# Dealing an expert's slots over groups of four partitions instead of filling them in order

## The edit

The numbers of the slots over the partitions are the same in both halves now. Inside each half, position 32a + 4b + r holds slot 32a + b + 8r, with a from 0 to 1, b from 0 to 7 and r from 0 to 3. So slots 0, 1, 2, ... 7 lie in partitions 0, 4, 8, ... 28, the next eight in 1, 5, 9, ... 29, and slots 32 and up begin at partition 32 in the same way. With one order for both halves, the reversed copy of the hidden rows is left out, and all four products of `rows_out` read `hT`.

```diff
-        hT_rev = sg
...
-            tie(pool.iota(slot_no[:, 0:CAP], [[1, CAP]], base=0, channel_multiplier=0, allow_small_or_imprecise_dtypes=True))
-            tie(pool.iota(slot_no[:, CAP:2 * CAP], [[-1, CAP]], base=CAP - 1, channel_multiplier=0, allow_small_or_imprecise_dtypes=True))
+            tie(pool.iota(slot_no[:].rearrange("p (x r) -> p x r", r=4), [[0, 2], [32, 2], [1, 8], [8, 4]], base=0, channel_multiplier=0,
+                          allow_small_or_imprecise_dtypes=True))
...
-                            rows = hT[ab] if n == ab else hT_rev[ab]
-                            last = pe.matmul(bank[6 + ab][64 * n:64 * n + 64, :], rows[:, 64 * f:64 * f + 64],
+                            last = pe.matmul(bank[6 + ab][64 * n:64 * n + 64, :], hT[ab][:, 64 * f:64 * f + 64],
                                              w2s[s][:, f, n * 512:(n + 1) * 512], start=f == 0, stop=f == 1)
...
-                    h = bank[5][:, ab * P:(ab + 1) * P]
-                    dve.tensor_copy(hT[ab][:], h)
-                    return dve.tensor_copy(hT_rev[ab][:].rearrange("p (f s) -> p f s", f=2), h.rearrange("p (f s) -> p f s", f=2)[:, :, ::-1])
+                    return dve.tensor_copy(hT[ab][:], bank[5][:, ab * P:(ab + 1) * P])
```

## The computation

```python
grp = jnp.argmax(g_logits, axis=-1)                    # top-1 of 4 groups
topv, topi = lax.top_k(sel, TOP_K_IN_GROUP)            # top-2 of its 8 experts
gates = (jax.nn.one_hot(grp, N_GROUPS)[:, :, None] * gate_in[:, None, :] * p_grp[:, :, None])
...
h = jax.nn.silu(jnp.einsum('nd,edf->nef', xt, w1)) * jnp.einsum('nd,edf->nef', xt, w3) * gates[..., None]
out = jnp.einsum('nef,efd->nd', h, w2)                 # D = 1024, 32 experts of width 256
```

## Where the time went without the edit

| what | value |
|---|---|
| time, median of 3 runs | 1157.53 us (1155.2 to 1157.68) |
| span of the profiled execution | 1155.4 us |
| TensorE (PE) busy | 1032.5 us, 89% of the span |
| VectorE (DVE) busy | 423.3 us, 37% |
| hardware DMA queue q1: weights and other plain transfers | 263.64 MB, 61.3% of 16 engines |
| software DMA queue q0: indirect fetches and scatters | 17.85 MB, 4.1% of 16 engines |
| chain that ended last | PE 65%, DMA 24% (expert weights 22%), DVE 6% |

### One profiled run, no edit

The page is one execution under the profiler, slowest core; times in us unless marked ns, Lnnn a source line. Parts: engine busy times, 40 slices in busy tenths (PEclk is TensorE's granted clock), DMA queues, the critical chain, the costliest instruction groups (busy, mean ns, idle before and its releaser), DMA issues.

```text
span 1155.4 us, 20558 instructions
## 1 busy us (share of the span) xinstructions
PE 1032.5 (89%) x8711; PEld 800.2 (69%) x8711; DVE 423.3 (37%) x969; ACT 311.4 (27%) x723; POOL 192.5 (17%) x191
## 2 busy tenths in 40 slices
PE   6999999999999899778877699999998999778785
PEld 6999988965898665444443499999997655444442
DVE  5242465247327311111103856545347221101016
ACT  6245344247214112111112521221232212111110
POOL 7344213130000222122110000000001222121110
PEclk9999999979899999899889889999999999888898
DMA  7423122420636999999996723243677999999975
GB/s 225 96 92 98 39 67 69 113 94 2 228 154 270 352 414 416 417 417 417 416 415 244 182 56 101 65 110 117 213 151 300 414 417 416 417 418 416 416 317 215
DMA packets 115013, 282.83 MB, mean 245 GB/s; under 512 B 23102, under 2 KB 70250, under 8 KB 98504
## 3 DMA queue, kind: packets, MB, share of 16 engines
q1 hardware_dynamic: 105192, 263.64, 61.3%
q0 software_dynamic: 9728, 17.85, 4.1%
HBM read 270.55 MB, written 27.02 MB: 258 GB/s over the span
## 4 chain that ended last, share of the span: by engine, by line
PE 65%; DMA 24%; DVE 6%; ACT 2%; SPq 1%; issue 1%; POOL 1%; DVEq 0%; POOLq 0%; ACTq 0%
DMA w<-in_w_dram 22%; PE banks L995 12%; PE banks L1091 12%; PE banks L934 10%; PE banks L702 10%; PE banks L701 6%; PE banks L1007 4%; DVE H L1897 2%; PE banks L673 1%; SPq L408 1%; PE banks L895 1%; PE banks L879 1%; PE banks L862 1%; DVE H L1904 1%; DMA xr<-x_rows,gidx 1%
## 5 line engine op out<-in xcount | busy, mean ns | idle before, releaser
L995 PE MATMUL banks<-w,xgT 128*64 128x256 f32 x2048 | 256.1, 409 | 67.1 <-DMA w<-in_w_dram 65.9
L995 PEld LDWEIGHTS banks<-w,xgT 128*64 128x64 f32 x2048 | 163.1, 148 | 168.8 <-DMA w<-in_w_dram 67.7
L1819 DVE TENSOR_TENSOR hh<-banks,sg 128x128 f32<-128x128 f32 x64 | 18.6, 291 | 399.1 <-ACT sg L1358 399.1
L606 POOL DMA_INDIRECT y_rows<-ys,yidx x60 | 59.6, 994 | 354.5 <-ACT ys L1373 354.5
L1007 PE MATMUL banks<-w,hT 128*64 128x512 f32 x256 | 116.9, 598 | 0.3
L1007 PE MATMUL banks<-w,sg 128*64 128x512 f32 x256 | 116.4, 599 | 0.0
L1091 PE MATMUL banks<-xc_hi,wc_hi 128*128 128x272 f32 x384 | 110.5, 290 | 0.3 <-DVE xc_lo L1440 0.3
L1091 PE MATMUL banks<-xc_lo,wc_hi 128*128 128x272 f32 x384 | 110.4, 290 | 0.0
L1091 PE MATMUL banks<-xc_hi,wc_lo 128*128 128x272 f32 x384 | 109.2, 294 | 0.9 <-DVE wc_lo L1910 0.9
L602 POOL DMA_INDIRECT xr<-x_rows,gidx x32 | 33.6, 1049 | 404.8 <-DVE yidx L1794 394.5
L592 POOL TENSOR_TENSOR wab_lo<-wab,wab_hi 128x512 fp32r<-128x512 f32 x56 | 77.1, 1407 | 128.2 <-ACT wab_hi L1167 127.5
(11 more groups left out here) (305 smaller groups left out, 1931.3 us busy)
## 6 DMA issues: line engine op xcount, KB each, us to landing
w<-in_w_dram SPq DMA_DIRECT2D x192, 1024.0 KB, 22.4
wab<-in_w_in_ab_dram SPq DMA_DIRECT2D x13, 1024.0 KB, 5.3
wc<-in_w_in_c_dram SPq DMA_DIRECT2D x24, 512.0 KB, 5.6
yab<-y_rows SPq DMA_DIRECT2D x16, 512.0 KB, 6.8
wo<-in_w_out_ab_dram SPq DMA_DIRECT2D x4, 1024.0 KB, 6.2
x_rows<-XF SPq DMA_DIRECT2D x8, 512.0 KB, 3.2
wo<-in_w_out_c_dram SPq DMA_DIRECT2D x4, 1024.0 KB, 5.9
H<-in_x_prompt_dram SPq DMA_DIRECT2D x4, 512.0 KB, 8.4
```

The source lines that it names most:

```text
L606: pool.indirect_dma_start(y_dram[l][:, :], bass.IndirectOffsetOnAxis(ap=index.bitcast(U32), axis=0), ys[i][:, :], None, bounds_check=4 * T ...
L995: last = pe.matmul(bank[hb][64 * f:64 * f + 64, 0:2 * P].rearrange("p (w j) -> p w j", w=2), xgT[i][:, k, 64 * ab:64 * ab + 64], w13[s][:, ...
L1819: dve.tensor_tensor(hh[ab][:], bank[3 + ab][:, P:2 * P], sg[ab][:], ALU.mult).then_inc(hh_ok, 1)
```

## Expected

The prediction took the weight stream to bound the expert loops, its end set by the most laden DMA engine. From 1157.5 us it took 2 x 4 for the two layers and 0.5 for the copy: 1149 us, range 1144 to 1156.5.

## On the chip

The edit saved 0.91% of the run time.

After the change the kernel takes 1146.05 us (median of 4 runs, 1145.1 to 1147.88) beside 1156.73 us for the kernel before (4 runs, 1155.2 to 1157.68). The ratio is 0.9909, with a 95% interval of 0.9895 to 0.9922: 0.9% faster. The profiled span fell from 1155.4 to 1144.5 us.

What follows compares the result with a forecast made beforehand.

Steps and rivals of the forecast that it cites:

- The weight stream limits the expert loops: Expert loops: the stream of weights is the limit, its last transfer waiting for the most laden DMA engine.
- The crowded slots: Fetches and scatters: filled slots crowd into the first groups of partitions, loading DMA engines unevenly; the change deals them evenly.
- The size by the tail: End of layer 1's weight stream: falling DMA share over 15.6 us loses about 5.8 us of all engines together.
- three quarters of 5.8 us: Part of that loss expected back: some 4 us in layer 1 and the same in layer 0.
- The copy costs nothing but 0.2 to 0.3 us: VectorE's reversed copy, 280 ns per expert: covered by products except at each layer's last pair, 0.2 to 0.3 us exposed.
- The sum, 1157.5 - 8 - 0.5: Whole kernel: 1157.5 us less 2 x 4 for the weight streams and 0.5 for the copy, about 1149.
- The way to the other side: Each pair's fetch lands 0.1 us or more later, TensorE waits, tail stays: about 1161 us; chance of slower 0.06.

## Looking back

### Why the prediction was right, and where its sum was off

The main cause of the gain is the deal of the slots, which ended the weight streams 5.0 and 3.4 us sooner; what it does, by all that the runs show, is to even the load of the DMA engines. With the slots in order and no reversed copy the kernel took 1155.47 us, as before (1155.61 us); with the slots dealt and a second copy put back it took 1147.15 us; with both parts 1146.05 us. A deal over groups of eight partitions instead of four made it 1172.43 us.

- **The weight stream limits the expert loops, and its most laden engine sets its end.** This held. The DMA share fell from full over 15.6 us at the end of layer 1's stream before, and over about 8 us after, and the last expert's products could start 5.0 and 3.4 us earlier in their layers. TensorE's wait for the last weights, which fell from 4.53 to 0.26 us in layer 0 and from 4.75 to 1.89 us in layer 1, shows it less well: with the slots dealt and a second copy put back, the streams ended 4.5 and 4.1 us sooner than before, at waits of 4.00 and 4.21 us.
- **The crowded slots make the load uneven, through the fetches and scatters.** This held too, and a deal over groups of eight partitions instead of four shows it from the other side: the share stood near a half for some 12 us (0.62, 0.52, 0.55), and the streams grew by 6.6 and 8.1 us. For a 1 MiB transfer to 128 partitions the Trainium skill, "DMA: Bandwidth & Descriptors", section "The descriptor swizzle", gives each group of four partitions, with the group 32 further on, to one engine. That deal fits the rule: with 34 slots filled on average it fills the first four or five of every eight partitions, so mostly every second engine. No row of a trace names an engine, and no run separates the fetches from the scatters, or the engine from anything else that the same partitions share.
- **The size by the tail, three quarters of 5.8 us, some 4 us in each layer.** The streams ended 5.0 us (layer 0) and 3.4 us (layer 1) sooner, 8.4 us together against 8 in the sum. The three quarters were a choice that no row backed, and the tail was read over whole windows (up to the end of the last transfer it is 5.4 us), so the close agreement is partly luck. In layer 1 TensorE's first pair of experts took 8.81 us after and 7.13 us before, at a granted clock of 0.60 in its first microseconds; the next weights were issued later and the DMA share dipped to 0.72 for 4 us. With a second copy put back the first pair took 7.13 us, the dip was not there (0.97), and the stream was 0.8 us shorter still, 225.6 us.
- **The copy costs nothing but 0.2 to 0.3 us at the last pair of each layer.** TensorE's wait there went from 0.94 to 0.73 us, that is 0.2 us, and the runs put the copy at most near the noise (1155.47 against 1155.61 us without the deal, 1147.15 against 1146.05 us with it).
- **The sum, 1157.5 - 8 - 0.5, left out what follows the stream.** This is the step that was off: 8.5 us were forecast and 10.7 measured (9.6 beside 13 later runs of the kernel before, whose median is 1155.61 us). In the profiled execution the last expert's products ran at the full clock behind the shorter wait (3.67 us instead of 5.02 and 5.33), which with the shorter copy gave 3.3 us up to each layer's last products. That is luck, of where a slow stretch falls: TensorE ran at a granted clock of 0.56 to 0.58 two experts earlier in layer 0 and of 0.77 to 0.80 in layer 1, so it came late to these products and waited little. With a second copy put back the same products took 5.27 and 5.36 us in a kernel only 1.1 us slower. Of the 3.3 us 2.2 were given back, because the last scatter, the load of the rows and VectorE's additions ended last instead. Another 1.4 us lie ahead of the first fetch of rows; the three other kernels that were run (slots undealt, a second copy put back, groups of eight partitions) began the first expert loop at 385.2 to 385.7 us, against 386.4 before and 385.0 after, so no run ties it to the deal.
- **The way to the other side, later fetches, did not come.** The median from issue to landing of a fetch went from 8.6 to 8.4 us, and TensorE waits for one only at the start of each layer, 1.7 us before and 1.8 us after.

What stays open is why the change gave less than a count of rows says. Counted with the reference's routing by the rule of the Trainium skill, "DMA: Bandwidth & Descriptors", section "The descriptor swizzle", the heaviest engine carried 840 and 786 KB of rows in the two layers before, 628 and 614 KB after, and 988 and 1002 KB in the deal over groups of eight, with a mean of 544 KB. At a sixteenth of 417 GB/s that is, as an estimate, 8.3 and 6.8 us less for the change, and 5.8 and 8.5 us more for the other deal. The second pair was measured almost whole (6.6 and 8.1 us), the first by half to three fifths (5.0 and 3.4 us). The same count overstates the tail before the change as well: 786 KB against the mean of 544 would leave 9.5 us in layer 1, and the share shows 5.4. That rows moved before or behind the full stretch don't count is argued and was not tried. That TensorE, waiting only 0.26 us at the end of layer 0, was nearly the limit itself does not explain it, as with a second copy put back, where it waited 4.00 and 4.21 us, the streams ended only 4.5 and 4.1 us sooner.

### What to carry to other kernels

Where a long stream of weights fills all DMA engines, small indirect transfers can set its end: 17.85 MB of rows beside 263.64 MB of plain transfers cost 8 to 10 us of 1157 by lying unevenly. Read the DMA share at the end of the stream: here a slope went with slots in order, and a plateau near a half with a deal that puts most rows on every second engine. Then put the filled rows where each engine gets the same number, by the partitions that it serves; spreading them widely over the wrong groups cost 17 us here.

### What the runs showed of the hardware

- Full mean share does not mean even load. Before the change the share was about 1.02 nearly through the stream; only the last microseconds showed the difference. That lighter engines ran ahead on transfers already queued (a weight transfer took a median of 22.4 us from issue to landing) is inferred from this, as the trace has only the mean.
- One and the same group of 32 products took 3.67 us at a granted clock of 1.00 and 5.33 to 5.36 us at 0.68 to 0.69. The low cases came behind waits of 4.21 and 4.75 us, the full one behind 1.89 us. The Trainium skill, "TensorE: Matmul & The Clock Gate", section "Part 1: The HAM clock gate (the "warmup" mystery)", names two levels, 1.2 and 2.4 GHz; the traces agree, a mean of 0.68 being a stretch that ran partly at each (5.33 / 3.67 is 1.45, and 1 / 0.68 is 1.47).
